# In the merge stage of a decoder step, VectorE adds all expert v rows and TensorE none

## The chip, the core and the metric

The kernel runs on one core of a Trainium2 chip. Five engines work beside each other, each through its own list of instructions in order: TensorE (PE in the profile, its weight loads PEld), VectorE (DVE), ScalarE (ACT), GpSimd (POOL) and SyncE (SP). They meet only at semaphores. Sixteen DMA engines move data between HBM and the on-chip memory SBUF; TensorE writes to PSUM. The metric is device time in microseconds (us), lower is better.

## What is computed

One inference step of a decoder layer for 1024 prompt tokens and 64 sample tokens: an input projection, two attention branches, their merge, and then a mixture of very many single-neuron experts (PEER). The part that matters here is the merge and the experts:

```python
def merge_branches(o_a, o_b, ga, gb, subln_g, lam_init, w_pa, w_pb, w_o):
    o_a = rms_norm(o_a, subln_g) * (1.0 - lam_init)
    y_a = o_a.reshape(b, t, W_DIFF) @ w_pa
    y_b = o_b.reshape(b, t, W_SB) @ w_pb
    return (jax.nn.sigmoid(ga) * y_a + jax.nn.sigmoid(gb) * y_b) @ w_o
...
def peer_ffn(xn, w_q, sub_keys, u_tab, v_tab):
    # q = xn @ w_q; top 16 x 16 keys per head; the best 16 pairs: idx (8 heads x 16), g = softmax
    act = gelu(einsum('td,thkd->thk', xb, u_tab[idx]))
    return einsum('thk,thkd->td', g * act, v_tab[idx])
```

For each token, 128 rows of `u_tab` are fetched and dotted with the token, and 128 rows of `v_tab` are fetched and added up with weights. A row has 1024 floats. The tokens are worked on in tiles of 128, so "one row" below is a gather of 128 x 1024 floats (512 KB), one table row for each token of the tile.

## The kernel before

After a first stage that projects two tiles, everything else is one program over **beats**. A turn has 128 beats; turn t attends, merges and routes tile t (turn 8 is the sample tile), while the experts of the tile e = t - 1 run. In beat b of a turn one u row (slot s = b - 6) and one v row (slot s = b - 30, both modulo 128) have their place. Below, "u75" or "v75" is the row whose place is beat 75.

- **The ring.** All rows land in `ring`, which has R = 9 places, in the order u, v, u, v. GpSimd issues the gathers one after another (`pool_gather`, L1255). Before gather g it waits until row g - 9 is used up, as `done_with` says. So u79 waits for v74, and v79 for u75.
- **u rows.** `dve_dot` (L2060), always on VectorE, one in each beat, ahead of the beat's other pieces.
- **v rows.** Either VectorE multiplies and adds the row to `acc` (`dve_add`, L2081), or TensorE adds it into PSUM with a diagonal matrix of the weights (`pe_add`, L1508, a product of 128 x 512 for each half, two records each in the trace), for which ScalarE makes the diagonal (`act_diag`, L1700). `v_on_dve(e, s)` says which. `v_place` numbers the rows of each kind.
- **Order.** Each engine's list is written beat by beat. TensorE: the beat's v row if it has one, then the pieces of tile t. VectorE: u dot, then its v row if it has one, then the pieces.
- **The merge stage**, beats 62 (`MERGE_AT`) to 84, one piece a beat: `turn_o` 62, `branch_a` 63 and 64, `mix_a` 65, `branch_b` 66 and 67, `mix_b` 68, `turn_m` 69, `out` 70 to 73, `residual` 74, `norm_x` 75, `turn_x` 76, `query` 77 to 80, `take_q` 81, `turn_q` 82, `key_scores` 83 and 84. It is a chain that goes to and fro: TensorE multiplies (L1344), VectorE takes the result from PSUM (`mix_a` L1854, `mix_b` L1857 and L1859, `residual` L1868, `norm_x` L1871 and L1875) or ScalarE does (`take_q` L1611), TensorE turns it (L1283), and so on. The weights of these products (512 KB a block) are loaded on SP's queue into four places, each as soon as the block four before it is used. From beat 85 (`KEYS_AT`) on VectorE searches the keys (from L1884), and all v rows are TensorE's.

Before, VectorE has the v rows of the merge stage but for five beats, `PE_GAPS` = 65, 68, 74, 75 and 81, which are TensorE's in turns 3 to 8 (in turns 1 and 2 VectorE has these rows, too, by the line ahead).

Of the kernel before, what the change touches and what calls it, by code (L numbers as in the profile page):

```python
# [57 lines left out]
GROUP = 16  # L58
JOIN_0 = 2
MERGE_AT = 62  # L60
PE_GAPS = (65, 68, 74, 75, 81)
KEYS_AT = 85
TURNED_EARLY = 3
NKEPT = 2
# [36 lines left out]
def build(nc, a, o):  # L101
# [20 lines left out]
    with ctx:  # L122
# [479 lines left out]
        with ExitStack() as stage:  # L602
# [208 lines left out]
            def slots_of(e):  # L811
                return NSLOT // 2 if e == NPT else NSLOT
# [48 lines left out]
            def v_on_dve(e, s):  # L861

                n = slots_of(e)
                turn, b = divmod((e + 1) * BEATS + ULAG + VLAG + s, BEATS)
                if turn == 1 or e == 0 or (turn == 2 and b < KEYS_AT):

                    return not (turn == 1 and KEYS_AT <= b < BEATS - 4) or s % 3 == 0
                if s < 3 or s >= n - 3:
                    return True
                if turn > NPT:  # L870
                    return s % 2 == 0 if b > ULAG + NS else s % 3 == 0
                if MERGE_AT <= b < KEYS_AT:
                    return b not in PE_GAPS
                return (b < MERGE_AT or turn == 2) and s % 3 == 0

            order, place = [], {}
# [6 lines left out]
            for kind, e, s in order:  # L883
                if kind == "v":
                    v_place[e, s] = v_count[v_on_dve(e, s)]
                    v_count[v_on_dve(e, s)] += 1

            def v_ends(e, on_dve):

                return 1 + max(v_place[e, s] for s in range(slots_of(e)) if v_on_dve(e, s) == on_dve)  # L890
# [34 lines left out]
            for u in range(HA):  # L925
                b = 5 + 4 * u
# [14 lines left out]
            for u in range(HA, 8):  # L941
                b = 21 + 9 * (u - HA)
# [1237 lines left out]
```

How the kernel before makes its waits and increments, by code:

```python
                def load_x(sp, t):  # L288
                    if t >= 2:
                        sp.wait_ge(s_xn, t - 1)
                    src = x_all[0][t * P:(t + 1) * P, :] if t < NPT else x_all[1]
                    sp.dma_start(xin[0:height(t), t % 2, :], src).then_inc(s_x[t % 2], 16)
# [1 line left out]
                def load_w(sp, n):  # L294
                    c, q = n // 4, n % 4
                    if n >= NWR:
                        sp.wait_ge(s_wlo, n - NWR + 1)
                    sp.dma_start(wraw[:, n % NWR], w_in[:, q * WB:(q + 1) * WB, c * CH:(c + 1) * CH]).then_inc(s_w[n % NWR], 16)
# [1 line left out]
                @block.sync  # L300
                def _(sp):
                    load_x(sp, 0)
                    load_x(sp, 1)
                    for n in range(4 * NCH):
                        load_w(sp, n)
                        if n >= 5 and n % 2 and (n - 1) // 2 < NT:
                            load_x(sp, (n - 1) // 2)
                    sp.wait_ge(s_slab_out, 16 * NSL)
                    for j in range(4):
                        sp.dma_start(b_weights(j), b_source(B_GROUPS[0][0], j)).then_inc(s_bw[j], 16)
                    sp.wait_ge(s_store, 16)
                    sp.wait_ge(s_dot, 2)
                    sp.dma_start(gain_ffn[:], a["norm_ffn"][0:1, :].broadcast_to([P, D])).then_inc(s_gffn, 16)
# [5 lines left out]
                def store_slab(pool, j):  # L320
                    pool.wait_ge(s_slab, j + 1)
                    pool.dma_start(slab_d[j, :, :], slab[:, j, :]).then_inc(s_slab_out, 16)
```

## Time and profile before

| | us |
|---|---|
| median of 3 runs | 3631.15 (3628.88 to 3632.02) |
| span of the profiled execution | 3780.3 |
| TensorE busy in it | 2881.4 |
| VectorE busy | 2661.7 |
| GpSimd busy | 2330.9 |
| ScalarE busy | 923.6 |

The profiled execution is 149 us (4.1%) longer than the median, so a share of the span carries over better than its last microsecond. Over the whole span HBM and SBUF exchange 359 GB/s, and the DMA engines are busy nine tenths of the time or more in 35 of 40 slices. In the rows further down a time is from the span's start; a bracket at a row's end is the idle time of that engine ahead of the instruction, and what ended it.

### The profile page before, as it was taken

To read this page: it belongs to the slowest core of one execution; us is meant where nothing else is said; L and a number is where in the kernel's file an instruction comes from. 1 tells how busy PE (TensorE), PEld (TensorE's weight loads), DVE (VectorE), ACT (ScalarE), POOL (GpSimd) and SP (SyncE) were. 2 spreads that over 40 slices of the span, in tenths; PEclk is the share of its full clock that TensorE was granted. 3 is DMA by queue.
4 is the path that set the end of the run, shared out by engine and by line. 5 is a ranking of instruction groups with operands and counts; after the bars stand their busy time and mean duration, and the time that the engine had idled before them with its cause. 6 is when DMAs were issued, how large, how long until landed. Compare 5 with 4: busy or idle time off the path is not lost.

```text
span 3780.3 us, 28653 instructions
## 1 busy us (share of the span) xinstructions
PE 2881.4 (76%) x7810; PEld 1308.4 (35%) x7810; DVE 2661.7 (70%) x5556; ACT 923.6 (24%) x1844; POOL 2330.9 (62%) x2214
## 2 busy tenths in 40 slices
PE   7989879778886677777777777777687767876645
PEld 5644434333333332333233323432243323322211
DVE  4215878798787667687778677866687767667664
ACT  5322211121113211231123122422242214312100
POOL 0001666676666756676677666766777667666775
PEclk9999989899998899889988999889988989989878
DMA  7544999999999999999999999999999999999998
GB/s 240 183 143 164 368 419 418 413 401 418 414 396 362 382 412 371 353 376 414 364 356 373 396 375 356 361 397 381 363 329 392 387 375 389 347 390 348 372 371 318
DMA packets 404599, 1359.62 MB, mean 360 GB/s; under 512 B 47539, under 2 KB 51763, under 8 KB 403290
## 3 DMA queue, kind: packets, MB, share of 16 engines
q0 software_dynamic: 315616, 1148.34, 78.7%
q1 hardware_dynamic: 62162, 163.81, 11.6%
q10 hardware_dynamic: 26664, 45.64, 3.3%
q8 instruction: 65, 1.06, 0.1%
q14 instruction: 92, 0.75, 0.1%
HBM read 1329.82 MB, written 27.80 MB: 359 GB/s over the span
## 4 chain that ended last, share of the span: by engine, by line
PE 24%; POOL 19%; DMA 18%; issue 15%; DVE 12%; another core or an unknown queue 3%; ACT 3%; SPq 1%; DVEq 0%; ACTq 0%; POOLq 0%
POOL t_ring L1255 19%; DMA t_ring<-in_peer_v,t_idx 7%; PE ps L1344 7%; PE ps L1508 6%; PE ps L1492 6%; DMA t_ring<-in_peer_u,t_idx 6%; DVE t_ring L2060 5%; DVE t_acc L2081 3%; DMA t_big<-in_peer_w_query 2%; DMA t_big<-in_w_out 2%; PE ps L1283 1%; PE ps L1314 1%; DMA val<-in_w_in 1%; DMA keyT<-in_cache_k_sb 1%
## 5 line engine op out<-in xcount | busy, mean ns | idle before, releaser
L1508 PE MATMUL ps<-t_ring,t_diag 128*128 128x512 f32 (+1 forms) x2472 | 1314.0, 661 | 480.2 <-DMA t_ring<-in_peer_v,t_idx 379.4
L1255 POOL DMA_INDIRECT t_ring<-in_peer_u,t_idx x1088 | 1143.5, 1051 | 843.8 <-issue 304.1
L1255 POOL DMA_INDIRECT t_ring<-in_peer_v,t_idx x1088 | 1170.4, 1076 | 447.2 <-issue 292.4
L2060 DVE CUSTOM_DVE_ANT_0 t_ring<-t_ring,ps 128x1024 f32<-128x1024 f32 x960 | 1161.8, 1214 | 334.7 <-DMA t_ring<-in_peer_u,t_idx 274.9
L1508 PEld LDWEIGHTS ps<-t_ring,t_diag 128*128 128x128 f32 (+1 forms) x2472 | 459.2, 202 | 1214.6 <-DMA t_ring<-in_peer_v,t_idx 682.8
L2081 DVE SCALAR_TENSOR_TENSOR t_acc<-t_ring,t_wgt,t_acc 128x1024 f32<-128x1024 f32 x469 | 603.7, 1287 | 123.1 <-DMA t_ring<-in_peer_v,t_idx 102.2
L1492 PE MATMUL ps<-val,keyT 128*128 128x512 f32 x800 | 385.1, 617 | 46.7 <-DMA val<-in_w_in 34.8
L1344 PE MATMUL ps<-t_big,t_pTr 128*128 128x512 f32 x696 | 345.0, 641 | 59.4 <-DMA t_big<-in_w_out 20.1
L1700 ACT ACTIVATE t_diag<-ident,t_wgt 128x128 f32<-128x128 f32 x583 | 218.6, 397 | 534.5 <-PE ps L1508 251.4
L1535 ACT COPY t_pTr<-ps 128x512 f32<-128x512 f32 (+3 forms) x216 | 110.5, 512 | 597.2 <-PE ps L1283 389.1
L1492 PEld LDWEIGHTS ps<-val,keyT 128*128 128x128 f32 x800 | 150.7, 197 | 221.6 <-issue 182.5
L1344 PEld LDWEIGHTS ps<-t_big,t_pTr 128*128 128x128 f32 x696 | 135.9, 203 | 257.7 <-issue 146.8
L2060 DVE CUSTOM_DVE_ANT_0 t_ring<-t_ring,t_xn_sb 128x1024 f32<-128x1024 f32 x128 | 155.4, 1220 | 52.0 <-DMA t_ring<-in_peer_u,t_idx 46.0
L1283 PE MATMUL ps<-ident,t_big 128*128 128x128 f32 x576 | 102.2, 292 | 112.1 <-ACT t_pTr L1535 56.4
L1314 PE MATMUL ps<-keyT,t_big 128*128 128x512 f32 (+3 forms) x384 | 170.7, 559 | 9.8 <-ACT t_big L1579 7.0
L1327 PEld LDWEIGHTS ps<-val,t_pTr 128*128 128x128 f32 x864 | 127.1, 219 | 75.9 <-issue 62.8
L1492 PE MATMUL ps<-val,xT_end 128*128 128x512 f32 (+1 forms) x320 | 151.1, 607 | 0.0
L1327 PE MATMUL ps<-val,t_pTr 128*128 128x64 f32 (+1 forms) x864 | 128.1, 301 | 23.8 <-issue 13.9
L1283 PEld LDWEIGHTS ps<-ident,t_big 128*128 128x128 f32 x576 | 72.7, 151 | 192.8 <-issue 121.0
L1682 ACT COPY val<-ps 128x512 f32<-128x512 f32 (+1 forms) x70 | 40.8, 582 | 301.3 <-PE ps L1492 209.0
L1314 PEld LDWEIGHTS ps<-keyT,t_big 128*128 128x128 f32 x384 | 76.2, 215 | 86.0 <-issue 85.6
L1832 DVE TENSOR_TENSOR_SCAN t_big<-t_big 128x128 f32<-128x128 f32 (+7 forms) x64 | 86.7, 1354 | 14.8 <-ACT t_big L1576 13.0
(229 smaller groups left out, 2263.7 us busy)
## 6 DMA issues: line engine op xcount, KB each, us to landing
t_big<-in_peer_w_query SPq DMA_DIRECT2D x72, 512.0 KB
t_big<-in_w_out SPq DMA_DIRECT2D x65, 512.0 KB
val<-in_w_in ACTq DMA_DIRECT2D x52, 512.0 KB
wraw<-in_w_in SPq DMA_DIRECT2D x40, 512.0 KB, 5.6
t_ring<-in_peer_u,t_idx POOLq DMA_INDIRECT x1088
t_ring<-in_peer_v,t_idx POOLq DMA_INDIRECT x1088
t_big<-in_w_proj_sb SPq DMA_DIRECT2D x19, 512.0 KB
proj_d<-val ACTq DMA_DIRECT2D x36, 256.0 KB
```

The source lines that it names most:

```text
L1255: pool.indirect_dma_start(row(kind, e, s), None, table, bass.IndirectOffsetOnAxis(ap=idx[:, e % 2, s:s + 1], axis=0)).then_inc(s_ring[g % ...
L1283: m = nc.tensor.transpose(ps[:, 6, k * P:k * P + n], blk, ident[0:n, 0:n])
L1314: m = nc.tensor.matmul(scores_of(t, hf)[:, c:c + wide], qz[:, u, hf, :], keyT[:, u, c:c + wide], start=True, stop=True)
L1327: m = nc.tensor.matmul(ps[:, 7, col:col + wide], pTr[:, kb, :], val[:, kb, u * P + hf * 64:u * P + hf * 64 + wide], start=(kb == 0), stop= ...
L1344: m = nc.tensor.matmul(ps[:, 2 + c, :], pTr[:, k, :], half, start=(k == blocks[0]), stop=(k == blocks[1] - 1))
L1492: m = nc.tensor.matmul(ps[0:height(t), bank_of(unit), :], xT_of(t, 2 * j + k, 2 * j + k + 1)[:, 0, :], b_weights(j)[:, k, :], start=(j == ...
L1508: m = nc.tensor.matmul(ps[0:n, c, :], diag[:, v_place[e, s] % NDG, 0:n], row("v", e, s)[:, c * CH:(c + 1) * CH], start=v_first(e, s), stop ...
L1535: act_T.raised_by(nc.scalar.copy(dst, src))
L1700: nc.scalar.activation(diag[:, k % NDG, 0:out_rows(e)], unit[:], ACT.Copy, scale=wgt[:, e % 2, s:s + 1]).then_inc(s_diag, 1)
L1832: nc.vector.tensor_tensor_scan(out=z[:, hf, kw - 1::-1], data0=rest[:, hf, kw - 1::-1], data1=rest[:, hf, kw - 1::-1], initial=1.0, op0=AL ...
L2060: nc.vector.tensor_tensor_reduce(out=row("u", e, s), in0=row("u", e, s), in1=x_row, scale=1.0, scalar=0.0, op0=ALU.mult, op1=ALU.add, accu ...
L2081: m = nc.vector.scalar_tensor_tensor(out=total, in0=row("v", e, s), scalar=wgt[:, e % 2, s:s + 1], in1=total, op0=ALU.mult, op1=ALU.add)
```

## The change

`PE_GAPS` goes, and with it its one use: in turns 3 to 8 the v rows of beats 65, 68, 74, 75 and 81, thirty in all, are now VectorE's.

```diff
-PE_GAPS = (65, 68, 74, 75, 81)
...
                 if MERGE_AT <= b < KEYS_AT:
-                    return b not in PE_GAPS
+                    return True
```

Since `v_on_dve` decides everywhere, the thirty `pe_add` and `act_diag` go, thirty `dve_add` come, `v_place` is renumbered, and GpSimd's waits for these rows look at VectorE's count. The lists of GpSimd and SP hold the same rows as before. All line numbers behind the constants fall by one.

VectorE at beats 64 to 66 of turn 5, before (`t_ring,ps` is a u dot, `t_acc<-t_ring,t_wgt` a v row, L1854 is `mix_a`):

```order
L2081 SCALAR_TENSOR_TENSOR t_acc<-t_ring,t_wgt,t_acc 128x1024
L2060 ISA t_ring,t_dots<-t_ring,ps 128x1024
L2060 ISA t_dots 128x1
L1854 TENSOR_TENSOR t_big<-ps,t_big 128x1024
L2060 ISA t_ring,t_dots<-t_ring,ps 128x1024
```

VectorE at the same place, after:

```order
L2080 SCALAR_TENSOR_TENSOR t_acc<-t_ring,t_wgt,t_acc 128x1024
L2059 ISA t_ring,t_dots<-t_ring,ps 128x1024
L2059 ISA t_dots 128x1
L2080 SCALAR_TENSOR_TENSOR t_acc<-t_ring,t_wgt,t_acc 128x1024
L1853 TENSOR_TENSOR t_big<-ps,t_big 128x1024
L2059 ISA t_ring,t_dots<-t_ring,ps 128x1024
```

The v row of beat 65 now stands on VectorE ahead of `mix_a`.

VectorE at beats 74 and 75 of turn 5, before (L1868 is `residual`, L1871 and L1875 `norm_x`):

```order
L2060 ISA t_ring,t_dots<-t_ring,ps 128x1024
L2060 ISA t_dots 128x1
L1868 TENSOR_TENSOR t_acc<-ps,t_big 128x1024
L2060 ISA t_ring,t_dots<-t_ring,ps 128x1024
L2060 ISA t_dots 128x1
L1871 RECIPROCAL t_rsx<-t_rmsx 128x1
L1875 SCALAR_TENSOR_TENSOR t_xn_sb<-t_acc,t_rsx,gain_ffn 128x1024
```

VectorE at the same place, after:

```order
L2059 ISA t_ring,t_dots<-t_ring,ps 128x1024
L2059 ISA t_dots 128x1
L2080 SCALAR_TENSOR_TENSOR t_acc<-t_ring,t_wgt,t_acc 128x1024
L1867 TENSOR_TENSOR t_acc<-ps,t_big 128x1024
L2059 ISA t_ring,t_dots<-t_ring,ps 128x1024
L2059 ISA t_dots 128x1
L2080 SCALAR_TENSOR_TENSOR t_acc<-t_ring,t_wgt,t_acc 128x1024
L1870 RECIPROCAL t_rsx<-t_rmsx 128x1
L1874 SCALAR_TENSOR_TENSOR t_xn_sb<-t_acc,t_rsx,gain_ffn 128x1024
```

One v row stands ahead of `residual`, which waits for TensorE, and one between the u dot behind it and `norm_x`.

TensorE from `branch_a` to `turn_m` in turn 5, before (L1508 are the v rows of beats 65 and 68):

```order
L1344 MATMUL ps<-t_wkept,t_pTr 128x512 x4
L1344 MATMUL ps<-t_big,t_pTr 128x512 x4
L1508 MATMUL ps<-t_ring,t_diag 128x512 x2
L1344 MATMUL ps<-xT_end,t_pTr 128x512 x2
L1344 MATMUL ps<-val,t_pTr 128x512 x2
L1344 MATMUL ps<-keyT,t_pTr 128x512 x2
L1344 MATMUL ps<-val,t_pTr 128x512 x2
L1508 MATMUL ps<-t_ring,t_diag 128x512 x2
L1283 MATMUL ps<-ident,t_big 128x128 x8
```

TensorE at the same place, after:

```order
L1343 MATMUL ps<-t_wkept,t_pTr 128x512 x4
L1343 MATMUL ps<-t_big,t_pTr 128x512 x4
L1343 MATMUL ps<-xT_end,t_pTr 128x512 x2
L1343 MATMUL ps<-val,t_pTr 128x512 x2
L1343 MATMUL ps<-keyT,t_pTr 128x512 x2
L1343 MATMUL ps<-val,t_pTr 128x512 x2
L1282 MATMUL ps<-ident,t_big 128x128 x8
```

Between `branch_a` and `branch_b`, and between `branch_b` and `turn_m`, TensorE has nothing of its own left.

## Rows read from the trace of the kernel before

**Rows 1.** Waits of GpSimd (total us, times, longest), merge stages of turns 3 and 8.

```profile
POOL t_ring L1255 <- PE ps L1508: 19.4, 4, 8.0
...
POOL t_ring L1255 <- PE ps L1508: 15.9, 3, 7.3
```

**Rows 2.** Timeline of turn 5, GpSimd (start, duration, ..., idle before): u70, u79, u86, u90.

```profile
2112.49 0.94 POOL L1255 DMA_INDIRECT t_ring<-in_peer_u,t_idx  x1 [5.69 <-PE ps L1508]
...
2143.97 0.94 POOL L1255 DMA_INDIRECT t_ring<-in_peer_u,t_idx  x1 [5.53 <-PE ps L1508]
...
2172.22 0.94 POOL L1255 DMA_INDIRECT t_ring<-in_peer_u,t_idx  x1 [7.14 <-PE ps L1508]
...
2183.91 0.94 POOL L1255 DMA_INDIRECT t_ring<-in_peer_u,t_idx  x1 [2.06 <-PE ps L1508]
```

**Rows 3.** Timeline of turn 5: v65, v74 with v75, v81, `turn_q`; `take_q` on ScalarE.

```profile
2110.34 1.88 PE L1508 MATMUL ps<-t_ring,t_diag 128*128 128x512 f32 x4
...
2141.81 3.60 PE L1508 MATMUL ps<-t_ring,t_diag 128*128 128x512 f32 x8
...
2170.07 1.88 PE L1508 MATMUL ps<-t_ring,t_diag 128*128 128x512 f32 x4
2171.79 0.60 PE L1283 MATMUL ps<-ident,t_big 128*128 128x128 f32 x4
...
2170.27 1.01 ACT L1611 COPY t_big<-ps 128x1024 f32<-128x1024 f32 x1 [19.47 <-PE ps L1344]
```

**Rows 4.** Timeline of turn 5, VectorE: `mix_a`, `mix_b`, `residual`, `norm_x`, u82.

```profile
2110.61 1.23 DVE L1854 TENSOR_TENSOR t_big<-ps,t_big 128x1024 f32<-128x1024 f32 x1 [5.01 <-PE ps L1344]
...
2119.12 1.22 DVE L1857 TENSOR_TENSOR t_big<-ps,t_big 128x1024 f32<-128x1024 f32 x1 [1.44 <-PE ps L1344]
...
2142.02 1.23 DVE L1868 TENSOR_TENSOR t_acc<-ps,t_big 128x1024 f32<-128x1024 f32 x1 [7.09 <-PE ps L1344]
...
2146.06 0.16 DVE L1871 RECIPROCAL t_rsx<-t_rmsx 128x1 f32<-128x1 f32 x1 [1.69 <-ACT t_rmsx L1608]
...
2164.34 1.22 DVE L2060 CUSTOM_DVE_ANT_0 t_ring<-t_ring,ps 128x1024 f32<-128x1024 f32 x1 [3.75 <-DMA t_ring<-in_peer_u,t_idx]
```

**Rows 5.** Timeline of turn 4: `mix_a` on VectorE, v65 on TensorE.

```profile
1721.44 1.22 DVE L1854 TENSOR_TENSOR t_big<-ps,t_big 128x1024 f32<-128x1024 f32 x1
...
1721.54 1.98 PE L1508 MATMUL ps<-t_ring,t_diag 128*128 128x512 f32 x4 [2.77 <-DMA t_ring<-in_peer_v,t_idx]
```

**Rows 6.** Stretches: from:to, length, engines' busy us, PE clock, DMA share, GB/s.

```profile
2165.00:2172.00 7.00, 5.97 (x15) 2.47 (x15) 4.21 (x6) 1.31 (x2) 0.09 (x1) 1.00 1.03 417
...
2114.00:2120.00 6.00, 6.00 (x15) 2.66 (x14) 4.56 (x7) 0.00 (x0) 4.74 (x5) 1.00 0.91 298
2966.00:2974.00 8.00, 6.21 (x39) 4.21 (x39) 5.96 (x15) 5.02 (x8) 6.09 (x7) 0.79 0.91 320
3406.00:3416.00 10.00, 7.37 (x50) 4.21 (x48) 5.84 (x15) 6.45 (x12) 7.56 (x6) 1.00 0.78 255
1400.00:1416.00 16.00, 10.69 (x52) 5.07 (x52) 10.00 (x27) 6.54 (x12) 11.40 (x12) 1.00 1.03 417
```

**Rows 7.** Timeline of turn 8: u90 on GpSimd, v85 on TensorE.

```profile
3420.03 0.94 POOL L1255 DMA_INDIRECT t_ring<-in_peer_u,t_idx  x1 [0.31 <-PE ps L1508]
...
3412.45 1.98 PE L1508 MATMUL ps<-t_ring,t_diag 128*128 128x512 f32 x4
```

**Rows 8.** Turn 5: a stretch with its clock; products of `out` and `query`.

```profile
2150.00:2153.00 3.00, 2.74 (x4) 1.19 (x5) 3.00 (x4) 0.80 (x3) 2.39 (x3) 0.50 1.02 414
...
2126.21 7.03 PE L1344 MATMUL ps<-t_big,t_pTr 128*128 128x512 f32 x16
...
2150.26 8.58 PE L1344 MATMUL ps<-t_big,t_pTr 128*128 128x512 f32 x16 [0.68 <-ACT t_pTr L1535]
```

**Rows 9.** Timeline of turn 5: a gather, and VectorE's v78 beside it.

```profile
2153.49 1.92 POOL L1255 DMA_INDIRECT t_ring<-in_peer_u,t_idx  x1 [0.30 <-issue]
...
2153.32 1.28 DVE L2081 SCALAR_TENSOR_TENSOR t_acc<-t_ring,t_wgt,t_acc 128x1024 f32<-128x1024 f32 x1
```

## The prediction

> **What bounds the kernel now.** I read the waits of GpSimd first, because it issues every gather, then the timelines of the three engines through one merge stage, and last the stretches with the DMA rate. What the reader is to see is that three things run close together here, and that the largest wait is not the dearest.
>
> GpSimd waits long for TensorE's v rows in the merge stage. In turns 3 and 8 it is 19.4 and 15.9 us [rows 1]; over the six turns the same row gives 98.7 us (19.4, 13.1, 18.4, 18.6, 13.3, 15.9). In turn 5 three waits make it up: 5.69 us for v65, 5.53 for v74 and 7.14 for v81 [rows 2]. The reason is order, not work: TensorE gets to v65 only behind `branch_a`, to v74 behind `out`, to v81 behind `query` [rows 3]. The rows lie in the ring meanwhile and block it.
>
> Yet the DMA engines do not notice most of this. While GpSimd stood still for v81 they moved 417 GB/s, and in turn 3 they moved 417 behind the same wait [rows 6]: up to nine rows and the weight blocks are under way, and that is more than the wait. Only in some places does the rate fall behind such a wait: to 298 GB/s in turn 5 behind v65, to 320 in turn 7 and 255 in turn 8 behind v81 [rows 6]. And VectorE is not full: ahead of `mix_a`, `mix_b`, `residual` and `norm_x` it waits 5.01, 1.44, 7.09 and 1.69 us in turn 5, and 3.75 for u82 [rows 4].
>
> So the merge stage is a chain of products and evictions whose late parts wait for weight blocks, under a DMA stream that is nearly always full. The span is 3780.3 us, as the table above has it, 149 more than the median 3631.15. I make the sum as a difference in the profiled execution and put the same difference on the median; scaled by 0.96 it would not differ by half a microsecond.
>
> **The change, part by part.**
>
> *TensorE loses thirty rows.* One is 1.72 us from start to start (2170.07 to 2171.79 [rows 3]), 52 us in all. On the chain little of it lies. v65 runs beside `mix_a` (2110.34 against 2110.61 [rows 3, 4]), and `branch_b` writes the PSUM that `mix_a` reads, so it has to wait for that anyway: nothing. v68 runs beside `mix_b`, v74 and v75 beside `residual` and the norm: nothing. v81 runs while ScalarE copies the query; that copy ends at 2171.28 (2170.27 + 1.01 [rows 3]), so with some time for the semaphore `turn_q` could start at about 2171.45 instead of 2171.79: 0.35 us a turn, **2.1 us gained**. ScalarE's thirty diagonals are off the path.
>
> *VectorE gains thirty adds of 1.28 us* [rows 9], 38 us. What covers them are the five waits above. v65 goes into the wait ahead of `mix_a`, v68 into that ahead of `mix_b` (1.44 against 1.28), v74 into 7.09, v75 into 1.69, v81 into 3.75 [rows 4]. If a cover is gone, the add costs its 1.28 us on the chain. It is gone in turn 4: there `mix_a` starts with no wait at all, and TensorE itself waited 2.77 us for v65's landing [rows 5]. The add would push the start of `mix_a` from 1721.44 to about 1722.7 and its end to 1723.9; `branch_b`, which starts behind v65 at about 1723.4 (1721.54 + 1.98, less the overlap), moves by some 0.6, and since VectorE comes 1.28 later to `mix_b`, too, some 0.4 more is lost there: **1.0 us lost**. In turn 3 `mix_a` has no cover either, but there `branch_b` waits for a weight block until well after it. So 28 of 30 adds are covered, one costs, one is hidden elsewhere.
>
> *GpSimd loses its three waits, but meets another at once.* This is the step that decides. Behind u70 comes v70, which needs u66's dot; that dot stands on VectorE behind `mix_a`, which waits for TensorE as before. So one gather goes out 5 us earlier, and the next is only 0.7 us earlier. At v74 the same holds: v79 needs u75's dot, behind `residual`. At v81 more is free: up to eight gathers (u86 to v89) can go out early, until u90, which needs v85. v85 is TensorE's before and after, behind `key_scores`. In turn 8 v85 is done at about 3414.3 and u90 goes out at 3420.03 [rows 7]: GpSimd would be there 5.7 us earlier. In turn 5 u90 already waits 2.06 us for v85 [rows 2]: nothing. Turns 3, 4, 6 and 7 give 2.2 to 3.5 by the same subtraction; in all 16.9 us.
>
> Is that time the kernel's? Where the DMA engines ran full on both sides of the wait, an earlier issue only queues longer. Turn 3 is such a case [rows 6], and turns 4 and 6 look the same. Where the rate fell, the earlier gathers fill it. Against 417 GB/s the stretches of turns 7 and 8 lack 8.0 x (1 - 320/417) = 1.9 and 10.0 x (1 - 255/417) = 3.9 us [rows 6]. Behind v65 of turn 5 just one gather of 524 KB moves up, worth 1.25 us at that rate. Between the bounds 0 (all of it queues) and 16.9 (GpSimd sets the pace from there) I take 1.9 + 3.9 + 1.25, **7.0 us gained**: nearer to the DMA rows, since DMA is full in most of these stretches.
>
> *The clock of TensorE.* With v74 and v75 gone (3.60 us [rows 3]) TensorE stands still from the end of `out` until `turn_x`. In turn 5 its clock is already at 0.50 of full speed, 1.2 GHz, for 2150 to 2153, and the first sixteen products of `query` take 8.58 us where sixteen of `out` took 7.03 at the full 2.4 GHz: 1.55 us lost today [rows 8]. A longer pause ahead should bring the low clock earlier. Bounds: nothing, or all sixteen at half speed, 14.06, which is 5.5 more a turn. I take a third of what is seen, 0.5 a turn, **3.0 us lost**. The Trainium skill, "TensorE: Matmul & The Clock Gate", section "Why this matters for your kernels", says to leave no long idle gaps between bursts of products, else the clock falls back to half; that speaks against this change, and rows 8 show such a fall behind the pause that is there already.
>
> *Adds and gathers beside each other.* A gather takes GpSimd 0.94 us as a rule [rows 2], but one that began 0.17 us after VectorE's v78 took 1.92 [rows 9]: it seems to stand until the add is over. The Trainium skill, "SBUF — State Buffer", section "Who interferes with whom", has the rule: a VectorE instruction with two SBUF inputs and a GpSimd instruction that reads SBUF shut each other out, and the first one keeps the port until its end. Rows 9 agree with it. Thirty more adds could lengthen thirty gathers by 0.98 each, 29 us; or none. Most fall where the gathers wait for something else afterwards, so I take **1.0 us lost**.
>
> Sum: -2.1 + 1.0 - 7.0 + 3.0 + 1.0 = -4.1 us. That is 3776 in the profiled execution and **3627 us** as a median, 0.1% less.
>
> **The rivals.**
>
> *GpSimd keeps what it wins.* If GpSimd's pace and not the DMA engines' rate bounds the beats behind the merge stage, u90 goes out 16.9 us earlier over the six turns and stays earlier. For it: a gather takes 1.24 us from start to start (0.30 + 0.94 [rows 2, 9]), two a beat are 2.5 us, and the executions that are timed are 149 us shorter than the profiled one, so DMA may be less full there. Against it: 417 GB/s through turn 3's stretch [rows 6]. Time: 3631 - 17 = 3614.
>
> *TensorE's clock falls earlier and stays low (slower).* Place: `turn_x` and the first half of `query`, six times. Price: half of the 5.5 us bound, 2.7 a turn, 16 us, and it decides once the gathers' gain is below that. For it: the clock falls there today [rows 8]. Against it: the products behind wait for weight blocks, and a full DMA stream hides some of a later chain. Time: 3647.
>
> *Every add holds a gather up (slower).* By the rule that rows 9 show all thirty adds at 0.98 us, on GpSimd's path: 29 us, 3660. Against it: an add delays only a gather that begins after it, and a gather that began first keeps its 0.94; VectorE's own order alternates with GpSimd's, so not every add meets one.
>
> That the change does not do what it says can be left out: the lists show thirty rows moved and nothing else.
>
> **How the numbers follow.** About 0.2%, 7.3 us, is what a measurement of this kernel tells from no change. The forecast has 0.52 (0.40 of it within 0.2%, 0.12 a little below, down to 3620), GpSimd's gain 0.24, the clock 0.16, the held gathers 0.08. So faster 0.12 + 0.24 = 0.36, same 0.40, slower 0.24. For the range I go from 3612, just under the first rival, to 3646, just under the clock's whole price; beyond lie the held gathers, part of the clock's case and little below: under 2 in 10.
>
> **What would show it.** In the trace after: GpSimd's row for L1508 in a merge stage falls from 13 to 19 us to little, and waits for L2060 take some of it. `mix_a`, `mix_b`, `residual` of turn 5 start as far from the turn's beginning as now. u86 follows v85 without a wait, and u90 waits for v85. The DMA rate in turns 7 and 8 behind v81 stays at about 400. The sixteen products of `query` take 9 us, not 11 to 14. What would make it wrong: `residual` or L1884 several us later in each turn (the chain pays), many more gathers at 1.9 us, or beats behind 85 that run faster with the DMA rate up (the first rival).

## The result, and the profile after

The changed kernel takes 3650.97 us (median of 5 runs, 3644.96 to 3653.75). The ratio to the kernel before is **1.0058, 95% interval 1.0041 to 1.0075: slower by about 20 us**. Run once more on another occasion it gave 1.0064 (1.0042 to 1.0085). The forecast was 3627 us, its range 3612 to 3646: wrong in sign, and outside the range.

The profile of [rows 1 to 9] is of an execution 149 us longer than the median, so I took a trace of the kernel before once more; "before" means this trace from here on (its lines have the same numbers). Those of the changed kernel are one lower, L1507 for L1508.

> The kernel before once more, for a trace whose span stands near the median of 3631 us, since the first profiled execution was 149 us longer. All theories: 3629 to 3635. What it is read for: if TensorE's clock is the cause, the products of branch_b, of turn_x, of the start of query and of key_scores run at full speed here and at half speed after the change; if the gathers are the cause, the merge stages have the same products and the gathers' mean duration differs.

Measured: 3619.13 us, span 3617.2, below the range given (the other executions of this kernel on that occasion have a median of 3623.28). The heads of the two pages, before and then after:

```profile
span 3617.2 us, 28653 instructions
...
PE 2839.2 (78%) x7810; PEld 1291.7 (36%) x7810; DVE 2665.0 (74%) x5556; ACT 929.7 (26%) x1844; POOL 2306.4 (64%) x2214
```

```profile
span 3651.5 us, 28407 instructions
...
PE 2807.5 (77%) x7690; PEld 1281.6 (35%) x7690; DVE 2699.5 (74%) x5586; ACT 922.2 (25%) x1814; POOL 2361.5 (65%) x2214
```

VectorE has its thirty adds more. TensorE has 120 records less (30 rows of 4), which were some 50 us, but its busy time falls by only 31.7: the rest of its work became slower. The stretches show where: merge stages of turns 3, 4 and 6, from u62's dot to u86's, before and then after (from:to, length, busy us of TensorE, its weight loads, VectorE, ScalarE, GpSimd, then the granted clock, DMA share, GB/s).

```profile
1309.80:1395.50 85.70, 65.19 (x185) 28.63 (x184) 58.48 (x77) 16.42 (x29) 50.17 (x49) 0.94 1.03 417
1674.90:1756.90 82.00, 66.75 (x185) 29.50 (x183) 57.67 (x78) 14.16 (x25) 49.79 (x45) 0.92 1.00 397
...
2404.20:2488.70 84.50, 68.41 (x186) 29.65 (x184) 57.69 (x77) 15.51 (x28) 52.07 (x48) 0.92 1.03 419
```

```profile
1311.60:1396.10 84.50, 62.90 (x159) 27.51 (x159) 63.79 (x82) 12.14 (x20) 55.52 (x49) 0.83 1.02 408
1675.20:1762.90 87.70, 63.12 (x152) 27.71 (x152) 63.53 (x83) 12.14 (x20) 56.55 (x49) 0.79 0.98 381
...
2417.80:2506.90 89.10, 61.18 (x152) 26.81 (x152) 63.47 (x83) 12.14 (x20) 59.03 (x50) 0.84 1.00 399
```

TensorE's clock falls from 0.92 to 0.94 down to 0.79 to 0.84, and two of the three stages are 5.7 and 4.6 us longer, one is 1.2 shorter. Over all six turns it falls from 0.90 to 0.94 down to 0.79 to 0.88, and the stages together go from 502.0 to 516.8 us. Over the whole execution the line of the merge products (L1344) alone is 16.4 us longer, with the same 864 records; before, then after (length, busy us, weight loads, clock, DMA share, GB/s):

```profile
0.00:3700.00 3700.00, 432.67 (x864) 172.09 (x864) 0.93 0.94 367
```

```profile
0.00:3700.00 3700.00, 449.11 (x864) 177.88 (x864) 0.92 0.94 367
```

The transposes (L1283) go from 150.19 to 156.61 us in the same view, `key_scores` (L1414) from 21.83 to 25.53. Turn 5 shows how (where products are numbered, as in "the first four products", the records of the trace are meant, two to a product of 128 x 512). TensorE before: `branch_a`, v65, the first block of `branch_b`, v68 (the three blocks between left out), `turn_m` (2064.62), the first block of `out` (2067.29) and `query`.

```profile
2049.81 3.60 PE L1344 MATMUL ps<-t_big,t_pTr 128*128 128x512 f32 x8
2053.24 1.88 PE L1508 MATMUL ps<-t_ring,t_diag 128*128 128x512 f32 x4
2054.96 1.88 PE L1344 MATMUL ps<-xT_end,t_pTr 128*128 128x512 f32 x4
...
2061.82 1.88 PE L1508 MATMUL ps<-t_ring,t_diag 128*128 128x512 f32 x4
2064.62 0.66 PE L1283 MATMUL ps<-ident,t_big 128*128 128x128 f32 x4 [0.92 <-DVEq L1861]
...
2067.29 1.98 PE L1344 MATMUL ps<-keyT,t_pTr 128*128 128x512 f32 x4 [0.68 <-ACT t_pTr L1535]
...
2092.84 9.22 PE L1344 MATMUL ps<-t_big,t_pTr 128*128 128x512 f32 x16 [0.68 <-ACT t_pTr L1535]
```

After: the same blocks, and `turn_x` (2101.69) with the first twenty products of `query`.

```profile
2056.49 3.60 PE L1343 MATMUL ps<-t_big,t_pTr 128*128 128x512 f32 x8
2063.54 3.68 PE L1343 MATMUL ps<-xT_end,t_pTr 128*128 128x512 f32 x4 [3.46 <-DVE t_big L1853]
...
2075.00 0.66 PE L1282 MATMUL ps<-ident,t_big 128*128 128x128 f32 x4 [2.63 <-DVEq L1860]
...
2077.67 3.47 PE L1343 MATMUL ps<-keyT,t_pTr 128*128 128x512 f32 x4 [0.68 <-ACT t_pTr L1534]
...
2101.69 1.11 PE L1282 MATMUL ps<-ident,t_xn_sb 128*128 128x128 f32 x4 [5.63 <-DVE t_xn_sb L1874]
...
2105.27 11.89 PE L1343 MATMUL ps<-t_big,t_pTr 128*128 128x512 f32 x20 [0.68 <-ACT t_pTr L1534]
```

Where v65 was, TensorE stands idle for 3.46 us, and the four products behind it take 3.68 us instead of 1.88: 1.2 instead of 2.4 GHz. Where v68 was, it stands idle for 2.63 us ahead of `turn_m` instead of 0.92, and behind `turn_m` the first block of `out` takes 3.47 instead of 1.98. The pause ahead of `branch_b` has a second cause on VectorE. `mix_a` before, and after behind v65's add:

```profile
2053.51 1.23 DVE L1854 TENSOR_TENSOR t_big<-ps,t_big 128x1024 f32<-128x1024 f32 x1 [2.00 <-PE ps L1344]
```

```profile
2061.07 1.28 DVE L2080 SCALAR_TENSOR_TENSOR t_acc<-t_ring,t_wgt,t_acc 128x1024 f32<-128x1024 f32 x1
2062.27 1.22 DVE L1853 TENSOR_TENSOR t_big<-ps,t_big 128x1024 f32<-128x1024 f32 x1
```

Before, VectorE waited 2.00 us for `branch_a` and began `mix_a` 0.1 us after it. Now `branch_a` ends at 2060.09, the add begins a microsecond later behind u65's dot, and `mix_a` starts 2.18 us late with no wait at all. Over the six turns `mix_a` starts 0.91 us after `branch_a` in the mean before, 2.48 after.

GpSimd loses its waits for the five rows, as forecast. Its waits in the merge stages of turns 3 and 8, to be read against [rows 1]; then three gathers of turn 5, against [rows 2]: the first that waits behind `mix_b`, the one behind `residual`, and u90.

```profile
POOL t_ring L1254 <- DVE t_dots L2059: 11.8, 5, 5.2
POOL t_ring L1254 <- PE ps L1507: 2.3, 1, 2.3
...
POOL t_ring L1254 <- DVE t_dots L2059: 14.3, 5, 7.5
```

```profile
2076.58 1.74 POOL L1254 DMA_INDIRECT t_ring<-in_peer_v,t_idx  x1 [3.72 <-DVE t_dots L2059]
...
2098.73 1.74 POOL L1254 DMA_INDIRECT t_ring<-in_peer_v,t_idx  x1 [4.76 <-DVE t_dots L2059]
...
2138.44 0.94 POOL L1254 DMA_INDIRECT t_ring<-in_peer_u,t_idx  x1 [7.15 <-PE ps L1507]
```

The waits for the five rows are gone (the 2.3 us in turn 3 are for an earlier row), waits for the u dots stand in their place, and u90 waits for v85. In the trace of before u90 of turn 5 had no such wait:

```profile
2124.89 0.94 POOL L1255 DMA_INDIRECT t_ring<-in_peer_u,t_idx  x1 [0.30 <-issue]
```

Over the six turns u90 waited 4.8 us before and waits 35.0 after (3.60 to 8.31 a turn): v85 stands on TensorE behind `key_scores`, and that is late. Behind the query the DMA rate of turns 7 and 8 is 418 and 416 GB/s, where before it was 371 and 303 over the same 9 to 10 us. But this is no gain: the fall comes a few us later instead, behind `key_scores`, and now in turns 4, 5 and 6, too, where there was none before. Twelve us of turns 4, 5 and 8, some 11 us behind the query's end, before and then after:

```profile
1760.00:1772.00 12.00, 8.59 (x19) 2.79 (x17) 9.78 (x37) 2.01 (x5) 9.08 (x10) 1.00 1.03 419
2125.00:2137.00 12.00, 9.02 (x19) 3.20 (x19) 10.68 (x43) 2.01 (x5) 9.25 (x10) 1.00 1.03 420
...
3288.00:3300.00 12.00, 7.93 (x16) 2.71 (x16) 8.78 (x36) 1.95 (x5) 9.27 (x9) 1.00 1.00 376
```

```profile
1767.00:1779.00 12.00, 10.56 (x24) 4.21 (x23) 8.97 (x38) 2.79 (x8) 8.62 (x10) 1.00 0.96 346
2137.00:2149.00 12.00, 10.84 (x24) 4.53 (x23) 8.97 (x38) 3.03 (x8) 8.13 (x9) 0.93 0.96 339
...
3315.00:3327.00 12.00, 8.59 (x20) 3.19 (x18) 8.22 (x37) 1.71 (x5) 9.87 (x8) 0.98 0.83 267
```

Turns 6 and 7 have 418 and 412 GB/s before, 352 and 367 after; the second trace of the change has such a fall in turns 5, 6 and 8. This is where a later chain can become time. Both executions move the same 1359.7 MB, so I count as lost what falls short of 417 GB/s. The six merge stages (417, 397, 410, 419, 416 and 393 GB/s before, 408, 381, 404, 399, 419 and 404 after) lose 10 us before and 18 after, the stretches behind them in turns 4 to 8 lose 1 and 12: 19 us more. That is an estimate from two traces whose spans are 34 us apart.

### The profile page after: what moved, and what is told of

It reads as the page before. It is cut to its first block, busy times and chain, and to the rows that moved or that the text cites. A ratio compares the mean times of both kernels' runs of the same rounds, so it can differ in the third digit from the quotient of the medians.

```text
span 3651.5 us, 28407 instructions
## 1 busy us (share of the span) xinstructions
PE 2807.5 (77%) x7690; PEld 1281.6 (35%) x7690; DVE 2699.5 (74%) x5586; ACT 922.2 (25%) x1814; POOL 2361.5 (65%) x2214
## 4 chain that ended last, share of the span: by engine, by line
POOL 22%; DMA 21%; PE 16%; issue 9%; DVE 9%; ACT 2%; SPq 0%; DVEq 0%; ACTq 0%
POOL t_ring L1254 22%; DMA t_ring<-in_peer_v,t_idx 12%; PE ps L1343 6%; PE ps L1507 5%; DMA t_ring<-in_peer_u,t_idx 5%; DVE t_ring L2059 3%; DVE t_acc L2080 2%; DMA t_big<-in_peer_w_query 2%; DMA t_big<-in_w_out 2%; PE ps L1282 1%; PE ps L1491 1%; DMA keyT<-in_cache_k_sb 1%; ACT t_pTr L1534 1%; PE ps L1413 1%; PE ps L1313 1%
## 5 line engine op out<-in xcount | busy, mean ns | idle before, releaser
L1254 POOL DMA_INDIRECT t_ring<-in_peer_u,t_idx x1088 | 1153.6, 1060 | 678.0 <-issue 270.0
L1507 PE MATMUL ps<-t_ring,t_diag 128*128 128x512 f32 (+1 forms) x2352 | 1232.5, 653 | 440.4 <-DMA t_ring<-in_peer_v,t_idx 414.0
L1254 POOL DMA_INDIRECT t_ring<-in_peer_v,t_idx x1088 | 1190.9, 1095 | 452.3 <-issue 265.4
L1507 PEld LDWEIGHTS ps<-t_ring,t_diag 128*128 128x128 f32 (+1 forms) x2352 | 429.0, 199 | 1130.2 <-DMA t_ring<-in_peer_v,t_idx 728.0
L2080 DVE SCALAR_TENSOR_TENSOR t_acc<-t_ring,t_wgt,t_acc 128x1024 f32<-128x1024 f32 x499 | 642.6, 1288 | 133.7 <-DMA t_ring<-in_peer_v,t_idx 125.5
L1343 PE MATMUL ps<-t_big,t_pTr 128*128 128x512 f32 x696 | 355.2, 657 | 61.1 <-DMA t_big<-in_w_out 18.1
L1313 PE MATMUL ps<-keyT,t_big 128*128 128x512 f32 (+3 forms) x384 | 161.7, 533 | 8.5 <-ACT t_big L1578 8.5
L1326 PE MATMUL ps<-val,t_pTr 128*128 128x64 f32 (+1 forms) x864 | 120.7, 290 | 13.4 <-issue 6.9
```

The lines of the kernel that those rows point to most:

```text
L1254: pool.indirect_dma_start(row(kind, e, s), None, table, bass.IndirectOffsetOnAxis(ap=idx[:, e % 2, s:s + 1], axis=0)).then_inc(s_ring[g % ...
L1313: m = nc.tensor.matmul(scores_of(t, hf)[:, c:c + wide], qz[:, u, hf, :], keyT[:, u, c:c + wide], start=True, stop=True)
L1326: m = nc.tensor.matmul(ps[:, 7, col:col + wide], pTr[:, kb, :], val[:, kb, u * P + hf * 64:u * P + hf * 64 + wide], start=(kb == 0), stop= ...
L1343: m = nc.tensor.matmul(ps[:, 2 + c, :], pTr[:, k, :], half, start=(k == blocks[0]), stop=(k == blocks[1] - 1))
L1507: m = nc.tensor.matmul(ps[0:n, c, :], diag[:, v_place[e, s] % NDG, 0:n], row("v", e, s)[:, c * CH:(c + 1) * CH], start=v_first(e, s), stop ...
L2080: m = nc.vector.scalar_tensor_tensor(out=total, in0=row("v", e, s), scalar=wgt[:, e % 2, s:s + 1], in1=total, op0=ALU.mult, op1=ALU.add)
```

## The experiments

Theory A: TensorE's clock falls in the pauses that the rows had filled. Theory B: the adds on VectorE cost, by holding gathers or delaying the chain. Theory C: the earlier gathers take DMA time from the weight blocks. The table has all runs: ratio to the kernel before with its interval; "chain", the time from u62's dot to the end of `key_scores`, mean of turns 3 to 8; "slow b" and "slow out", in how many of these six turns the first four products of `branch_b` and of `out` take over 3 us instead of 1.9; "products", L1344's busy time. The last four are from one trace each, of an execution up to 17 us off the median of its kernel, so a small difference in them says nothing.

| run | ratio | chain us | slow b | slow out | products us |
|---|---|---|---|---|---|
| before (b0) | 1 | 82.2 | 0 | 1 | 432.7 |
| the change (two runs) | 1.0058, 1.0064 | 87.0, 86.8 | 3, 4 | 6, 6 | 449.1, 446.5 |
| fill | 1.0013 (0.9997 to 1.0029) | 84.0 | 2 | 3 | 437.4 |
| hold | 1.0075 (1.0051 to 1.0099) | 85.9 | 3 | 6 | 439.9 |
| fill_hold | 1.0027 (1.0008 to 1.0046) | 85.0 | 5 | 4 | 435.2 |
| moved_74_75_81 | 0.9998 (0.9981 to 1.0015) | 84.2 | 1 | 1 | 429.8 |
| moved_65_68 | 1.0042 (1.0021 to 1.0063) | 87.5 | 5 | 6 | 443.7 |
| fill_65_68 | 1.0032 (1.0013 to 1.0051) | 86.3 | 3 | 3 | 444.8 |
| fill_74_75_81 | 1.0054 (1.0036 to 1.0072) | 86.2 | 4 | 6 | 442.5 |
| thin_rows (two runs) | 1.0030, 1.0032 (1.0013 to 1.0048) | 84.7, 85.4 | 1, 2 | 6, 6 | 445.7, 441.0 |
| no_rows | 1.0032 (1.0016 to 1.0049) | 84.7 | 1 | 6 | 442.1 |
| spare_adds | 1.0000 (0.9982 to 1.0019) | 82.0 | 1 | 0 | 427.1 |
| thin_and_spare_adds | 1.0042 (1.0023 to 1.0061) | 86.3 | 4 | 6 | 447.8 |
| no_rows_and_spare_adds | 1.0064 (1.0041 to 1.0087) | 85.5 | 5 | 6 | 441.5 |
| before_warm | 0.9981 (0.9965 to 0.9997) | 81.4 | 0 | 0 | 407.1 |
| after_warm | 0.9970 (0.9954 to 0.9985) | 80.3 | 0 | 0 | 413.0 |

"Slow out" sorts the ratios, "slow b" doesn't: six slow starts of `out` go with 1.0030 to 1.0075, three or four with 1.0013 to 1.0032, none or one with 0.9970 to 1.0000; five slow starts of `branch_b` go with anything from 1.0027 to 1.0064.

**Products in the pauses, and GpSimd held.** `fill`, on the changed kernel:

```diff
+                    if 3 <= beat // BEATS <= NPT and beat % BEATS in PE_GAPS:
+                        for c in range(2):
+                            nc.tensor.matmul(ps[:, 7, :], ident[:], subkT[:, 4 * c:4 * c + 4, :], start=True, stop=True)
```

> The changed kernel with two products (identity by a table that lies in SBUF, into a PSUM bank that is idle there) at each of the thirty places where TensorE lost a row; VectorE still adds all v rows, GpSimd is free as after the change. Theory A (TensorE's clock falls in the emptied pauses): most of the 20 us comes back, 3630 to 3638. Theory B (the thirty adds on VectorE hold gathers, or delay mix_a, mix_b and norm_x): no change, 3648 to 3655, or a little more, since the products take time. Theory C (earlier gathers take DMA time from the weight blocks): no change, 3648 to 3655.

`hold`, on the changed kernel; `k0`, `e0`, `s0`, `turn`, `b` are the row whose slot is taken over and its beat:

```diff
+                    if k0 == "v" and 3 <= turn <= NPT and b in PE_GAPS:
+                        pool.wait_ge(s_wu, turn * NW + {65: 4, 68: 8, 74: 16, 75: 16, 81: 24}[b])
```

> The changed kernel with GpSimd held as long as before: the gather that takes over the slot of each of the thirty rows waits until TensorE has finished branch_a, branch_b, out or query, as it did through TensorE's row. Theory A (clock) and theory B (adds): no gain, 3648 to 3655. Theory C (earlier gathers take DMA time from the weight blocks): most of the 20 us comes back, 3630 to 3638. The prediction's own first term, 7 us gained by earlier gathers, would make it 7 us slower than after the change, 3658.

`fill` takes away most of the loss, as theory A has it, though VectorE still adds all rows and GpSimd is still free. `hold` brings nothing back, though it frees GpSimd a row's 1.7 us earlier than the kernel before, so theory C falls; a run further down loses as much without the earlier gathers. Both at once:

> The changed kernel with the products at all thirty places and GpSimd held as before: what is left of the change is only that VectorE does thirty adds more. If the adds cost nothing, 0.999 to 1.001; at 0.98 us of held gather each they would cost up to 29 us, 1.008. Against the kernel with the products alone (1.0013 of before) it gives the worth of the earlier gathers with the clock kept: the prediction's 7 us would make this one 1.003.

It comes out at 1.0027. `hold` is 0.1 to 0.2% above the change, and `fill_hold` 0.14% above `fill`: 4 to 6 us for the earlier gathers both times, near the 7.0 of the sum, but each difference is smaller than its intervals, so this isn't shown; a third pair, further down, gives nothing.

**Which rows.** `PE_GAPS = (65, 68)` kept, so that 74, 75 and 81 alone move; then `PE_GAPS = (74, 75, 81)`; then the products of `fill` at two or at three of the beats only (`PE_GAPS[:2]`, `PE_GAPS[2:]`).

> Half of the change: only the rows of beats 74, 75 and 81 go to VectorE; those of 65 and 68 stay on TensorE. Theory A (clock): the pauses ahead of turn_x and of key_scores are empty, those ahead of branch_b and turn_m are not, and the share of the 20 us goes by the products that run at half speed, about half of it: 3638 to 3645. Theory B (an add ahead of mix_a and mix_b delays the chain): the rows at 65 and 68 are the dear ones, so 3631 to 3636.

> The other half of the change: only the rows of beats 65 and 68 go to VectorE; those of 74, 75 and 81 stay on TensorE. The half with 74, 75 and 81 alone had cost nothing (0.9998 of the time before). Reading A1 (only the clock in branch_b and the first products of out is dear): this half costs all of it, a ratio of 1.005 to 1.007. Reading A2 (either half is hidden by the slack of the full DMA stream, and only both together are not): 1.000 to 1.002. If the adds on VectorE ahead of mix_a and mix_b were the cause, it would be 1.005 too, and then fill_65_68 would not mend it.

> The changed kernel with the two idle-bank products only at beats 65 and 68 (twelve places), nothing at 74, 75 and 81. A1: the time before, 0.999 to 1.002. A2: about the same, 0.999 to 1.002. If the fill worked by the clock ahead of turn_x, query and key_scores: still slow, 1.004 to 1.006.

> The changed kernel with the products only at beats 74, 75 and 81 (eighteen places), nothing at 65 and 68. A1: no help, 1.005 to 1.007. A2: the time before, 1.000 to 1.002.

Moving the three late rows costs nothing (0.9998), though the chain is 2.0 us a turn longer in its trace. That goes against theory A as it was first put, with about half of the loss here, and is what theory B gave. Moving the two early ones costs most of it (1.0042), a little less than reading A1 has; how v65 and v68 share in it was not tested. A1 is theory A narrowed to these two rows, and what tells it from B are the runs of the next group. Filling the late pauses alone doesn't help (1.0054); filling the early ones alone was expected to mend all and gave 1.0032, about half. The trace offers a reason: the products stand right behind `branch_a`, and where VectorE is late TensorE is idle again behind them, 3.61 us in turn 6, before a `branch_b` that starts with 3.78 us for four products.

**TensorE's activity alone, VectorE's adds alone, and both.** `thin_rows` leaves everything of the kernel before as it is but the width of these thirty rows; `no_rows` leaves their products out. `spare_adds` is the kernel before with thirty adds more.

```diff
-                    m = nc.tensor.matmul(ps[0:n, c, :], ..., row("v", e, s)[:, c * CH:(c + 1) * CH],
+                    m = nc.tensor.matmul(ps[0:n, c, 0:32], ..., row("v", e, s)[:, c * CH:c * CH + 32],
...
+                if 3 <= turn <= NPT and b in PE_GAPS:
+                    pe.sem_inc(s_sum, 1)
+                    return
...
+                    if 3 <= turn <= NPT and b in PE_GAPS:
+                        nc.vector.scalar_tensor_tensor(out=gain_fin[:], in0=gain_ffn[:], scalar=0.0, in1=gain_fin[:],
+                                                       op0=ALU.mult, op1=ALU.add).then_inc(s_spare, 1)
```

> The kernel before, in which each of the thirty rows on TensorE has only 32 of its 512 columns in each half, so that its products are almost empty. It leaves out 15/16 of these thirty rows in the sum. Waits, slots, gathers, diagonals and VectorE's work are those of before; only TensorE's activity is gone. Theory A (the clock in the emptied pauses is the cause): 1.004 to 1.006, with the first products of branch_b and of out at about 0.9 us each instead of 0.47. Theory B (thirty adds more on VectorE) and theory C (earlier gathers): 0.998 to 1.001.

> The kernel before with thirty adds more on VectorE, of the same form, size and place as those of the change, on two tables that stay as they are (0 times one plus the other); TensorE keeps its thirty rows. Theory A alone: 0.999 to 1.001. If the adds cost what is left between the kernel with products and held gathers and the one before (1.0027): 1.002 to 1.004. Every add holding a gather by 0.98 us: 1.008.

> Both edits at once: the thirty rows on TensorE with 32 columns in each half (15/16 of these rows is left out of the sum), and thirty spare adds more on VectorE. Alone the thin rows gave 1.0030 and the spare adds 1.0000, the whole change 1.0058. If the adds stay free on the slower chain: 1.002 to 1.004, as the thin rows alone, and the whole change must then be nearer to that on this chip, too. If an add ahead of mix_a costs as soon as TensorE's chain is the later one: 1.005 to 1.007.

> The changed kernel itself once more, on the same chip as the two others. Theory: 1.004 to 1.007, as before. If it comes out nearer to the thin rows, 1.003 to 1.004, nothing besides the clock is left to be explained.

> The kernel with thin rows once more, on the same chip as the changed kernel. 1.002 to 1.004 if the thin rows give about half of the loss; 1.005 to 1.006 if they give all of it.

> The kernel before without any product for the thirty rows: TensorE waits for their landing and diagonal as before, gives the slot free and goes on. It leaves these thirty rows out of the sum. Waits, slots, gathers, diagonals and VectorE's work are those of before. If the few columns of the thin rows still kept some of the clock and the clock is the whole loss: 1.005 to 1.007. If the rest of the loss (0.3%) comes from VectorE's adds on the slower chain: 1.003 as the thin rows.

> The same without the thirty rows, and with thirty spare adds on VectorE: of the change only GpSimd's earlier gathers are missing. Clock alone: as the one without rows, 1.005 to 1.007. Adds on the slower chain: 1.005 to 1.007 here and 1.003 there.

Three runs in which only TensorE's activity is missing give 1.0030, 1.0032 and 1.0032, half of the loss. The adds alone give 1.0000, within 0.2%. Rows gone and adds together give 1.0064, the whole loss; with thin rows they give 1.0042, in between. So no cost of the adds is seen as long as TensorE's rows stand in the pauses. Once they don't, the adds cost 0.32% by the one pair (interval from nearly nothing to 0.6%) and 0.1% by the other, which doesn't tell it from nothing: that half of the loss is likely and not shown. Of the change `no_rows_and_spare_adds` lacks only the earlier gathers, and it takes as long as the change, so by this pair they are worth 0 to 2 us. Turn 5 shows how an add can count. TensorE ahead of `branch_b`, `no_rows`:

```profile
2047.97 3.60 PE L1344 MATMUL ps<-t_big,t_pTr 128*128 128x512 f32 x8
2052.95 1.99 PE L1344 MATMUL ps<-xT_end,t_pTr 128*128 128x512 f32 x4 [1.39 <-DVE t_big L1858]
```

`no_rows_and_spare_adds`, TensorE, and VectorE's spare add with `mix_a`:

```profile
2049.63 3.60 PE L1346 MATMUL ps<-t_big,t_pTr 128*128 128x512 f32 x8
2057.09 3.68 PE L1346 MATMUL ps<-xT_end,t_pTr 128*128 128x512 f32 x4 [3.86 <-DVE t_big L1860]
```

```profile
2054.68 1.22 DVE L2136 SCALAR_TENSOR_TENSOR gain_fin<-gain_ffn,gain_fin 128x1024 f32<-128x1024 f32 x1
2055.82 1.22 DVE L1860 TENSOR_TENSOR t_big<-ps,t_big 128x1024 f32<-128x1024 f32 x1
```

Without the row the pause is 1.39 us and `branch_b` starts at full speed. With the add ahead of `mix_a` it is 3.86 us, and the clock is down. The columns tell the two apart: without the rows `out` starts slow in all six turns, with adds or without; `branch_b` does in 1, 2 and 1 turns without the adds and in 4 and 5 with them. In `spare_adds` `mix_a` is late, too (2.14 us in the mean), but a row stands in the pause: `branch_b` starts slow in one turn, `out` in none, and the time stays.

The adds do hold gathers, a little. `spare_adds`' page has the u gathers at 1060 ns and the v gathers at 1081, before they were 1035 and 1069. For 1088 of each that is 40 us more of GpSimd, but the trace of before taken here has the shortest gathers of all. Six traces without the thirty adds have 2289 to 2314 us of gathers, eleven with them 2313 to 2348; the means are 2305 and 2328, some 23 us apart. The time is 1.0000 of before, within 7 us: GpSimd has idle time for it.

**Keeping the clock.** `before_warm` and `after_warm` put a product of 256 columns behind every four transposes of the merge stage; `after_warm` also has fills as long as the pauses.

```diff
                 for g in range(2):
                     pe_four(pe, src, g)
+                    pe_warm(cols)
...
+                        pe_warm({65: 1536, 68: 1280, 74: 1536, 75: 1280, 81: 512}[beat % BEATS])
```

> The kernel before with a product of 256 columns into the idle bank behind every four transposes of the merge stage (turns 3 to 8), where TensorE waits 0.68 us for the eviction. In the trace of before the first products of out and of query run at half speed behind these pauses, some 1.6 and 1.6 us a turn. Theory A with all of it on the path: 20 us less, 0.995; if the full DMA stream hides it: 0.999 to 1.001.

> The changed kernel with these products behind the transposes and longer fills at the five beats (1536, 1280, 2816 and 512 columns), about as long as TensorE's pauses there. Theory A: the clock stays up through the merge stage, so at least as good as the shorter fill (1.0013), 0.997 to 1.001, and it can be the best of all since GpSimd is free as well. If a fill as long as the pause delays the chain: 1.002 to 1.005.

Both are faster than the kernel before, 0.19% and 0.30%. TensorE in `after_warm`, turn 4, from the end of `out` through `turn_x` to `query` (L1292 are the added products):

```profile
1718.75 4.89 PE L1292 MATMUL ps<-subkT,ident 128*128 128x512 f32 x12
1724.54 0.66 PE L1283 MATMUL ps<-ident,t_xn_sb 128*128 128x128 f32 x4 [0.90 <-DVE t_xn_sb L1883]
1725.03 0.60 PE L1292 MATMUL ps<-subkT,ident 128*128 128x256 f32 x2
...
1727.20 7.13 PE L1350 MATMUL ps<-t_big,t_pTr 128*128 128x512 f32 x16 [0.24 <-ACT t_pTr L1543]
```

Sixteen products of `query` take 7.13 us, at full speed; before they took 8.58 [rows 8] or 9.22 (turn 5 above). So the version with the lowest ratio has VectorE's thirty adds, the free GpSimd and a TensorE that multiplies a table it doesn't need. Whether it is better than `before_warm`, 0.9970 against 0.9981, the intervals leave open.

## Why the prediction was wrong

**The step that failed: "The clock of TensorE".** It gave 0.5 us a turn, 3.0 in all, and looked only at the pause that v74 and v75 leave, ahead of `turn_x`. The mechanism was right; place and size were not. In its own place the term was about right: the first sixteen products of `query` go from 9.26 to 9.87 us, 0.6 a turn. The loss lies at v65 and v68, of which the first part said "nothing", because `branch_b` has to wait for `mix_a` anyway. The waiting is the same, but behind it the products start at half speed. Per turn, first to last product, `branch_b` goes from 7.19 to 8.53 us, `out` from 17.77 to 19.36 and `query` from 20.12 to 20.70 (means of six turns): 2.9 of the 3.5 us stand where the prediction did not look. With the rows gone and no adds (`no_rows`) `out` has 19.23 and `branch_b` 7.94; with the adds as well, 19.16 and 8.75. By rows, products, transposes and `key_scores` are 16.4 + 6.4 + 3.7 = 26.5 us longer; removing the activity alone costs the kernel 0.3%, 11 us, where the sum had 3.0.

**The covers of the adds.** "28 of 30 adds are covered" held in its outcome for the adds alone (`spare_adds` 1.0000), but likely not together with the empty pauses. v65's add was to go into a wait of 5.01 us ahead of `mix_a` in turn 5 [rows 4]; in the trace near the median that wait is 2.00, in turns 4 and 7 there is none, and after the change there is none in turn 5 either. It varies from trace to trace: in `no_rows`, without any add, it is 0.01 in turn 5, and `mix_a` starts 0.11 us behind `branch_a`; with the adds of `no_rows_and_spare_adds` it starts 2.59 behind. One turn of one trace was no measure of a cover. The 1.0 us for turn 4 was the right mechanism, priced for one turn of the four (4 to 7) in which `mix_a` is now late with no wait. With TensorE idle it also brings the clock down: 0.1 to 0.3% by two pairs of runs, about 4 to 12 us, where the sum had 1.0.

**Held gathers.** Gathers do get longer, by some 23 us in the mean of the traces, near the rival's 29. But that is not on the path: `spare_adds` has 1.0000, where the rival had 1.008. The 1.0 us of the sum agrees with it, and the rival falls.

**GpSimd's waits.** As forecast, the rows' waits became waits for dots, and u90 waits for v85. The 7.0 us gained are not shown: three pairs of runs give 4, 6 and 0 to 2 us, each less than its intervals. The sum filled the falls of the DMA rate that it saw behind the query and took v85's time as it was. But v85 stands behind `key_scores`, moves with the chain, and the falls came back behind it, deeper. That "a full DMA stream hides some of a later chain" held for the three late rows (0.9998) and not for the whole change.

**`turn_q`, 2.1 us gained.** It starts 1.06 us after the start of `take_q` in turn 5 (2125.45 to 2126.51), where [rows 3] have 1.52. `key_scores` eats it: its products are 3.7 us longer in sum.

**The rivals.** "TensorE's clock falls earlier and stays low" came nearest: 3647, with a chance of 0.16. It had the wrong place, and no part for VectorE, so that its number lies only 4 us off is in part luck. The bound of the clock's term, 5.5 us a turn, was drawn for one pause of five; drawn for each of them it would have decided the sum. The Trainium skill, "TensorE: Matmul & The Clock Gate", section "Why this matters for your kernels", warns of idle gaps between bursts of products, and here it was the gaps that decided: the loss is at the pauses of 3.46 us ahead of `branch_b` and of 2.6 ahead of `turn_m`, and products without use in the five pauses bring most of it back (1.0013).

## What to carry to other kernels

Work that stands in a waiting engine's pause may be what keeps that engine fast: before taking a row out of a TensorE pause, price every pause it leaves by the products that follow it, at half the clock. A cover that holds an edit alone needn't hold it together with another part of the same change, so ask of each pair of parts whether one lengthens the pause that the other empties. And where the clock falls in short pauses, a few products of no use may be the cheapest work in the kernel.

## What was not expected of the hardware

The length of the one pause straight ahead doesn't settle the clock; what stood before it counts as well. Behind 1.39 us `branch_b` ran at full speed in `no_rows` (1.99 us for four products), yet in turn 5 of `thin_and_spare_adds` it ran at half (3.78) behind a pause of 1.38 us: there 3.51 us of idle time and a thin row of 0.97 stood ahead of that pause. `out` is alike: behind two transposes of 0.66 us each, with pauses of 0.68 around them, its first four products took 1.98 us before and 3.47 after; what differs is what stood ahead, v68 and a pause of 0.92 or no row and 2.63. Two records of 0.30 us in each such pause, behind 4.89 us of other products, let `query` start at full speed in all six turns of `after_warm`; in `before_warm`, where v74 and v75 stand ahead, it did so in two of six. Thirty adds more on VectorE came with some 23 us more of gathers, and the kernel's time stayed within 7 us.
